# Dense-up experts streamed through four buffers instead of two, three parts in two steps, gates multiplied with tokens innermost

## The chip, the cores and the metric

The kernel runs on one core of one Trainium2 chip. The metric is the device time of one execution in microseconds; lower is better. All data is float32.

## The reference, cut to what matters

Two transformer blocks run one after the other over 256 tokens of 2048 channels. Each ends in a PEER layer: every token picks, in each of 8 heads, its 16 best of 16384 experts (128 x 128 keys), each expert being one row of a down table and one row of an up table.

```python
u_sel = jnp.take(expert_down, ib, axis=0)
act = jnp.einsum('tkd,td->tk', u_sel, hb)
w = gb * jax.nn.gelu(act, approximate=False)
v_sel = jnp.take(expert_up, ib, axis=0)
return jnp.einsum('tk,tkd->td', w, v_sel)
```

The second block has the same layer under other names (`u_tab`, `v_tab`). Everything else (norms, attention, state-space layer, recurrent layer) is not touched by the change.

## The kernel before

Each block has a first part (projections, attention and so on) and an expert phase. The expert phase of a layer computes the same sum over experts in two ways at once. The 128 first keys are ranked by how much the tokens want them. For the 32 most wanted keys (DENSE) all 128 experts of the key are computed for all tokens as dense matrix products. All other chosen experts are fetched row by row with indirect DMAs; rows that belong to a dense key get an index out of bounds and are skipped.

**The gathered stream** sets the order of the phase. A layer has 16 units (UNITS: 2 token tiles x 8 heads) of 16 experts (TOPK), so 256 fetches of down rows and 256 of up rows, each of up to 128 rows of 8 KB. GpSimd issues them (`gathers`, `fetch` at L633) into a ring of eight slots in `big`, up and down in turn; each waits until its slot was used (`slot_free`). Place 2n-16 is the up fetch of step n and place 2n-15 the down fetch. VectorE makes the dot product of each down fetch with its tokens (`row_dot`, L2002), ScalarE the gelu of a unit, and TensorE the weighted sum of each up fetch (`row_sums`, L1065, eight instructions a step). A step n is one dot (unit n // 16) and one row sum (of the unit before). There are 272 steps: the first 16 have no row sum, and steps 256 to 271 have no dot. Before the row sums of a unit, the weights have to be made from its last dot (`row_gelu` L1459, `spread_weights`, `turn_weights` L1019, `weight_blocks` L2021).

**The dense work** is woven into these steps by hand, in `expert_products` on TensorE and `peer_units` on ScalarE and VectorE:
- Down products: `down_quarter` (L989), weights of 1 MB a key through two buffers `sdn` in columns 12288 to 16383 of `wring`; up to step 99. `dense_gelu` writes the result to `dense_w`, columns 0 to 8191 of `wring`, stored as key, then token.
- Gates, steps 101 to 168 (`GATE_AT`): one-hot matrices of eight tokens a batch, from VectorE (L2060) and ScalarE (L1442, L1445), are multiplied (L1042), copied (L1454) and turned (L1053). The one-hots and the copy lie in columns 8192 to 9983 of `wring`. `take_gates` (L2070, on VectorE, 16 a layer) multiplies 16 tokens' gates into `dense_w`. It counts on `gate_evac`.
- Up products, from step 169 (`FIRST_UP`): 128 parts a layer (4 quarters of the 2048 channels x 32 keys). A part is 2 matmuls of 128x128 by 128x512, seen in the profile as 4 instructions (`up_part`, L1006). `up_part_at(n)` says how many parts are done before step n. SP streams the tables in buffers of four parts: four DMAs of 256 KB each (L525) into `sup`, two buffers in the columns of `sdn`. The first two wait for the last down product, each later one for the product two buffers ago.
- After each quarter (32 parts) VectorE adds the two sums to x (`add_dense`, L2042) at the step in which `up_part_at` reaches the quarter's end; TensorE's first part of the next quarter waits for that (`du_evac`), as both use the banks `dense_out`.

In a step TensorE issues first the row sum, then the down quarters or up parts. After the row sums of a token tile VectorE adds them to x in four pieces (L2033).

After the expert phase of the first layer SP waits for all up products (`sup_used`) and then fills the eight slots of `wring` with the first weights of the second block (`fill`, L471); the second block's first products are L699. After the second layer it stores the output.

Two constants made by GpSimd for the second block are announced by semaphores of their own (`inv_ready`, `causal_ready`), and earlier constants by `consts_ready`.

```python
def quarter_at(n):
    return min(4 + max(n - TOPK, 0) * 3 // 2, 4 * DENSE)
GATE_AT = {101 + 2 * i: i for i in range(GATE_N)} | {136 + 2 * i: GATE_N + i for i in range(GATE_N)}
FIRST_UP = 169
dense_w = wring[:, 0:DENSE * T].rearrange("p (r n) -> p r n", r=DENSE)
```

Of the kernel before, what the change touches and what calls it, by code (L numbers as in the profile page):

```python
# [14 lines left out]
ds = bass.ds  # L15

P = 128
# [22 lines left out]
GRP = P // TOK_G  # L40
RING = 8
GATHERS = 2 * UNITS * TOPK
DENSE = 32
# [84 lines left out]
FIRST_UP = 169  # L128

# [5 lines left out]
def up_part_at(n):  # L135
    return min(max(n - FIRST_UP, 0) * 4 // 3, 4 * DENSE)


def two_blocks(nc, a, out):

    ctx = ExitStack()
    with ctx:
# [3 lines left out]
        def sem(name):  # L146
            return ctx.enter_context(nc.semaphore(name))


        wring = sb("wring", SLOTS * SLOT)  # L150
# [119 lines left out]
        sup_full = [sem(f"dense_up_full{b}") for b in range(2)]  # L270
# [17 lines left out]
        inv_ready = sem("inv_freq_ready")  # L288
# [16 lines left out]
        causal_ready = sem("causal_ready")  # L305
# [71 lines left out]
        sup = wring[:, 12288:16384].rearrange("p (b r c) -> p b r c", b=2, r=4)  # L377
# [86 lines left out]
        def _(sp):  # L464
# [40 lines left out]
            def dense_experts(layer, r_pq, down_t, up_t):  # L505
# [10 lines left out]
                for m in range(DENSE):  # L516
                    b, n = m % 2, layer * DENSE + m
                    if m < 2:
                        sp.wait_ge(sdn_used, (layer + 1) * DENSE)
                    else:  # L520
                        sp.wait_ge(sup_used, n - 1)
                    for j in range(4):
                        c, r = divmod(4 * m + j, DENSE)
                        key = sp.value_load(dense_u[0:1, r:r + 1], min_val=0, max_val=NKEY - 1)  # L524
                        sp.dma_start(sup[:, b, j, :], up_t[c][ds(key, 1)].rearrange("r p c -> (r p) c")).then_inc(  # L525
                            sup_full[b], 16)
# [38 lines left out]
        def _(pool):  # L565
# [107 lines left out]
            pool.sem_inc(inv_ready, 1)  # L673
# [6 lines left out]
            pool.sem_inc(causal_ready, 1)  # L680
# [5 lines left out]
        def _(pe):  # L686
# [307 lines left out]
            def up_part(layer, i):  # L994
# [8 lines left out]
                if r % 4 == 0:  # L1003
                    pe.wait_ge(sup_full[m % 2], 64 * (layer * (DENSE // 2) + m // 2 + 1))
                for t in range(NT):
                    mm = pe.matmul(dense_out[t][:, :], dense_w[:, r, t * P:(t + 1) * P], sup[:, m % 2, r % 4, :],  # L1006
                                   start=(r == 0), stop=(r == DENSE - 1))
# [609 lines left out]
        def _(v):  # L1617
# [446 lines left out]
            def take_gates(layer, b):  # L2064
# [4 lines left out]
                w = dense_w[:, :, b * 16:(b + 1) * 16].rearrange("p r n -> p n r")  # L2069
                v.tensor_tensor(w, gate_bank[:, 0:16 * DENSE].rearrange("p (n r) -> p n r", r=DENSE), w,  # L2070
# [67 lines left out]
            v.wait_ge(inv_ready, 1)  # L2138
# [167 lines left out]
            v.wait_ge(causal_ready, 1)  # L2306
# [65 lines left out]
```

## Time and profile before

| what | value |
|---|---|
| runs | 4087.33, 4100.92, 4101.37 us |
| median | 4100.92 us |
| the profiled execution | 4092.09 us |
| its span | 4090.4 us |
| TensorE / VectorE / ScalarE / GpSimd busy | 82% / 59% / 20% / 40% |
| moved by DMA | 1066.64 MB |

PE is TensorE's matmuls, PEld its weight loads, DVE VectorE, ACT ScalarE, POOL GpSimd, SP the engine that issues loads; PEq, SPq and so on are their queues of instructions. Times in a profile are counted from the start of the span. DMA is the mean busy share of the 16 DMA engines; by the way it is taken it can come out a little over 1. q0 is the queue of GpSimd's indirect fetches, q1 that of SP's loads. In a row of a timeline the first number is the start, the second the length; in brackets stands how long the engine was idle before, and what ended it. "Share" behind a DMA queue is the time its packets took, as a share of 16 engines over the window.

### The profile page before, as it was taken

To read this page: it belongs to the slowest core of one execution; us is meant where nothing else is said; L and a number is where in the kernel's file an instruction comes from. 1 tells how busy PE (TensorE), PEld (TensorE's weight loads), DVE (VectorE), ACT (ScalarE), POOL (GpSimd) and SP (SyncE) were. 2 spreads that over 40 slices of the span, in tenths; PEclk is the share of its full clock that TensorE was granted. 3 is DMA by queue.
4 is the path that set the end of the run, shared out by engine and by line. 5 is a ranking of instruction groups with operands and counts; after the bars stand their busy time and mean duration, and the time that the engine had idled before them with its cause. 6 is when DMAs were issued, how large, how long until landed. Compare 5 with 4: busy or idle time off the path is not lost. (4 is left out here: it accounts for less than half of the span.)

```text
span 4090.4 us, 41049 instructions
## 1 busy us (share of the span) xinstructions
PE 3345.4 (82%) x13955; PEld 1701.1 (42%) x13955; DVE 2393.0 (59%) x4239; ACT 835.3 (20%) x1964; POOL 1627.5 (40%) x1133
## 2 busy tenths in 40 slices
PE   8998998999888787446888889888888874568888
PEld 6343434444765453112222258456755541112222
DVE  3887885410197778976555322511877788765553
ACT  1222224300111003663000012221101126640000
POOL 0000000000066566688656400000566666887564
PEclk9999999999999898677988999979989986679989
DMA  6343432343389999899999863413899988999998
GB/s 220 107 126 102 125 114 93 103 144 124 133 312 372 374 369 350 306 339 364 356 395 384 340 207 103 144 62 124 301 357 373 365 337 282 329 325 382 377 373 338
DMA packets 317005, 1066.64 MB, mean 261 GB/s; under 512 B 95634, under 2 KB 104674, under 8 KB 215906
## 3 DMA queue, kind: packets, MB, share of 16 engines
q0 software_dynamic: 147456, 717.84, 46.2%
q1 hardware_dynamic: 134240, 335.05, 23.1%
q10 hardware_dynamic: 35120, 11.33, 1.2%
q8 instruction: 105, 1.72, 0.2%
q14 instruction: 84, 0.69, 0.0%
HBM read 1417.99 MB, written 2.10 MB: 347 GB/s over the span
## 5 line engine op out<-in xcount | busy, mean ns | idle before, releaser
L2002 DVE CUSTOM_DVE_ANT_0 sc<-big,hs 128x2048 f32<-128x2048 f32 x512 | 1174.3, 2294 | 623.5 <-DMA big<-in_peer_down,sc 296.3
L699 PE MATMUL bank<-wring,ht 128*128 128x512 f32 (+1 forms) x1792 | 793.0, 601 | 2.4 <-ACT ht L1231 1.7
L1065 PE MATMUL bank<-big,sc 128*32 128x512 f32 x4096 | 648.5, 719 | 96.3 <-DVE sc L2021 53.5
L1006 PE MATMUL bank<-wring 128*128 128x512 f32 x1024 | 536.3, 660 | 87.1 <-DMA wring<-in_dense_up 82.0
L633 POOL DMA_INDIRECT big<-in_peer_up,sc x256 | 400.4, 1564 | 310.3 <-PE bank L1065 148.4
L989 PE MATMUL bank<-ht,wring 128*128 128x256 f32 x2048 | 522.1, 408 | 0.9 <-ACT wring L1420 0.9
L699 PEld LDWEIGHTS bank<-wring,ht 128*128 128x128 f32 x1792 | 342.4, 194 | 421.4 <-issue 415.6
L633 POOL DMA_INDIRECT big<-in_peer_v,sc x256 | 393.8, 1538 | 290.2 <-PE bank L1065 157.6
L989 PEld LDWEIGHTS bank<-ht,wring 128*128 128x128 f32 x2048 | 400.5, 202 | 212.8 <-issue 157.3
L633 POOL DMA_INDIRECT big<-in_peer_u,sc x256 | 406.2, 1587 | 190.6 <-DVE sc L1976 92.4
L633 POOL DMA_INDIRECT big<-in_peer_down,sc x256 | 401.0, 1567 | 194.1 <-DVE sc L1976 92.3
L1006 PEld LDWEIGHTS bank<-wring 128*128 128x128 f32 x1024 | 192.4, 204 | 434.9 <-issue 314.5
L1042 PE MATMUL bank<-wring 128*32 128x128 f32 x1024 | 61.5, 382 | 244.3 <-ACT wring L1445 146.6
L1065 PEld LDWEIGHTS bank<-big,sc 128*32 128x32 f32 x4096 | 100.8, 121 | 366.2 <-issue 213.1
L641 POOL MEMSET sc<- 128x128 f32 x2 | 0.4, 205 | 612.4 <-DVE hs L1638 612.4
L949 PE MATMUL bank<-ht,wring 128*128 128x256 f32 x1024 | 230.1, 380 | 1.4 <-ACT ht L1231 1.4
L595 POOL TENSOR_TENSOR sc<-big,cn 128x128 f32<-128x128 f32 x32 | 15.0, 498 | 530.2 <-DMA big<-in_ssm_c_im 530.2
L1459 ACT ACTIVATE sc<-sc 128x16 f32<-128x16 f32 x32 | 6.9, 215 | 973.0 <-DVE sc L2002 973.0
L1445 ACT ACTIVATE wring<-wring,sc 128x128 f32<-128x128 f32 x512 | 204.0, 481 | 2.1
L949 PEld LDWEIGHTS bank<-ht,wring 128*128 128x128 f32 x1024 | 190.6, 190 | 25.8 <-ACT ht L1231 1.9
L1442 ACT ACTIVATE wring<-cn,sc 128x128 f32<-128x128 f32 x512 | 156.3, 389 | 81.3 <-PE bank L1042 41.4
L1042 PEld LDWEIGHTS bank<-wring 128*32 128x32 f32 x1024 | 34.1, 144 | 325.9 <-ACT wring L1445 193.7
(376 smaller groups left out, 2981.4 us busy)
## 6 DMA issues: line engine op xcount, KB each, us to landing
wring<-in_w_in SPq DMA_DIRECT2D x84, 1024.0 KB, 5.5
wring<-in_dense_down SPq DMA_DIRECT2D x64, 1024.0 KB
wring<-in_dense_up SPq DMA_DIRECT2D x256, 256.0 KB
wring<-in_w_out SPq DMA_DIRECT2D x32, 1024.0 KB, 5.0
wring<-in_w_attn_o SPq DMA_DIRECT2D x16, 1024.0 KB, 5.0
wring<-in_peer_w_query SPq DMA_DIRECT2D x16, 1024.0 KB, 4.7
wring<-in_peer_w_q SPq DMA_DIRECT2D x16, 1024.0 KB, 4.8
wring<-in_glu_w_a SPq DMA_DIRECT2D x8, 1024.0 KB, 4.9
```

Of the source, the lines that this page charges most:

```text
L595: pool.tensor_tensor(b_pad[:, d, part], b_st[:, part, d].unsqueeze(2).broadcast_to([P, PAIRS, 2, 16]), mask_b.unsqueeze(1).unsqueeze(3).br ...
L633: pool.indirect_dma_start(out=gslot[:, m % RING, :], out_offset=None, in_=table[0], in_offset=bass.IndirectOffsetOnAxis(ap=index, axis=0), ...
L699: mm = pe.matmul(dense_bank[2 * pair + t][:, 0:w_cols], lhs[:, k, t * P:(t + 1) * P], wslot[:, b, kk * w_cols:(kk + 1) * w_cols], start=(k ...
L949: mm = pe.matmul(dense_bank[i % 4][:, 0:T], wslot[:, b, k * P:(k + 1) * P], hT[:, k, :], start=(k == 0), stop=(k == KD - 1))
L989: mm = pe.matmul(bank[:, (r % 2) * T:(r % 2 + 1) * T], sdn[:, r % 2, k * P:(k + 1) * P], hT[:, k, :], start=(k == 0), stop=(k == KD - 1), ...
L1006: mm = pe.matmul(dense_out[t][:, :], dense_w[:, r, t * P:(t + 1) * P], sup[:, m % 2, r % 4, :], start=(r == 0), stop=(r == DENSE - 1))
L1042: mm = pe.matmul(bank[32 * q:32 * q + 32, col:col + P], hot_a[:, j, :], hot_b[:, j, :], start=True, stop=True, skip_group_check=True)
L1065: mm = pe.matmul(acc_bank[j][32 * q:32 * q + 32, :], w_blocks[:, u % 2, g, :], gslot[:, m % RING, q * 512:(q + 1) * 512], start=(u % PH == ...
L1442: ins = act.activation(hot_b[:, i, :], iota_t[:, 0:P], ACT.Abs, scale=-1.0, bias=i2[i])
L1445: ins = act.activation(hot_b[:, i, :], hot_b[:, i, :], ACT.Relu, scale=minus[i], bias=gate[i])
L1459: act.activation(sub(rGE)[:, b * TOPK:(b + 1) * TOPK], sub(rAC)[:, b * TOPK:(b + 1) * TOPK], ACT.Gelu).then_inc(gelu_ready, 1)
L2002: v.tensor_tensor_reduce(dot_out, gslot[:, m % RING, :], h[:, u // PH, :], 1.0, 0.0, ALU.mult, ALU.add, sub(rAC)[:, i:i + 1]).then_inc(dot ...
```

## The change

The dense-up stream gets four buffers of a megabyte. The two new ones lie where keys' scores, one-hots and gates had been (columns 8192 to 12287 of `wring`); their first loads wait for the last gates (`gate_evac`), and each later load for the product four buffers ago. The up products run at three parts for two steps instead of four for three, from the same first step, so they are finished before step 255 instead of 265; the adds to x follow the same function. `take_gates` walks key, then token (contiguous in `dense_w`, strided by 32 elements in the PSUM bank of the gates) instead of token, then key (contiguous in the bank, strided by 256 elements in `dense_w`). Two semaphores are folded into `consts_ready`, which is then awaited at 2 and 3.

```diff
@@ -126,6 +126,7 @@
...
 FIRST_UP = 169
+SUPS = 4
 
...
@@ -133,7 +134,7 @@
...
 def up_part_at(n):
-    return min(max(n - FIRST_UP, 0) * 4 // 3, 4 * DENSE)
+    return min(max(n - FIRST_UP, 0) * 3 // 2, 4 * DENSE)
 
...
@@ -267,7 +268,7 @@
...
         sdn_used = sem("dense_down_used")
-        sup_full = [sem(f"dense_up_full{b}") for b in range(2)]
+        sup_full = [sem(f"dense_up_full{b}") for b in range(SUPS)]
         sup_used = sem("dense_up_used")
...
@@ -285,7 +286,6 @@
...
         rope_loaded = sem("rope_loaded")
-        inv_ready = sem("inv_freq_ready")
         ang_ready = sem("angles_ready")
...
@@ -302,7 +302,6 @@
...
         qk2_ready = sem("qk2_ready")
-        causal_ready = sem("causal_ready")
         hd_copied = sem("head_copied")
...
@@ -374,7 +373,7 @@
...
         sdn = wring[:, 12288:16384].rearrange("p (b c) -> p b c", b=2)
-        sup = wring[:, 12288:16384].rearrange("p (b r c) -> p b r c", b=2, r=4)
+        sup = [wring[:, lo:lo + 2048].rearrange("p (r c) -> p r c", r=4) for lo in (12288, 14336, 8192, 10240)]
         hot_b = wring[:, 8192:8192 + GATE_T * P].rearrange("p (n c) -> p n c", n=GATE_T)
...
@@ -514,15 +513,17 @@
...
                 for m in range(DENSE):
-                    b, n = m % 2, layer * DENSE + m
+                    b, n = m % SUPS, layer * DENSE + m
                     if m < 2:
                         sp.wait_ge(sdn_used, (layer + 1) * DENSE)
+                    elif m < SUPS:
+                        sp.wait_ge(gate_evac, (layer + 1) * GRP)
                     else:
-                        sp.wait_ge(sup_used, n - 1)
+                        sp.wait_ge(sup_used, n - SUPS + 1)
                     for j in range(4):
...
                         key = sp.value_load(dense_u[0:1, r:r + 1], min_val=0, max_val=NKEY - 1)
-                        sp.dma_start(sup[:, b, j, :], up_t[c][ds(key, 1)].rearrange("r p c -> (r p) c")).then_inc(
+                        sp.dma_start(sup[b][:, j, :], up_t[c][ds(key, 1)].rearrange("r p c -> (r p) c")).then_inc(
                             sup_full[b], 16)
...
@@ -670,14 +671,14 @@
...
             st.wait()
-            pool.sem_inc(inv_ready, 1)
+            pool.sem_inc(consts_ready, 1)
 
...
                                            fill=-HUGE, base=0, pattern=[[-1, P]], channel_multiplier=1))
-            pool.sem_inc(causal_ready, 1)
+            pool.sem_inc(consts_ready, 1)
             popularity_constants(1)
...
@@ -1001,9 +1002,9 @@
...
                 if r % 4 == 0:
-                    pe.wait_ge(sup_full[m % 2], 64 * (layer * (DENSE // 2) + m // 2 + 1))
+                    pe.wait_ge(sup_full[m % SUPS], 64 * (layer * (DENSE // SUPS) + m // SUPS + 1))
                 for t in range(NT):
-                    mm = pe.matmul(dense_out[t][:, :], dense_w[:, r, t * P:(t + 1) * P], sup[:, m % 2, r % 4, :],
+                    mm = pe.matmul(dense_out[t][:, :], dense_w[:, r, t * P:(t + 1) * P], sup[m % SUPS][:, r % 4, :],
                                    start=(r == 0), stop=(r == DENSE - 1))
...
@@ -2066,8 +2067,8 @@
...
                     v.wait_ge(dd_evac, (layer + 1) * (DENSE // 2))
-                w = dense_w[:, :, b * 16:(b + 1) * 16].rearrange("p r n -> p n r")
-                v.tensor_tensor(w, gate_bank[:, 0:16 * DENSE].rearrange("p (n r) -> p n r", r=DENSE), w,
+                w = dense_w[:, :, b * 16:(b + 1) * 16]
+                v.tensor_tensor(w, gate_bank[:, 0:16 * DENSE].rearrange("p (n r) -> p r n", r=DENSE), w,
                                 ALU.mult).then_inc(gate_evac, 1)
...
@@ -2135,7 +2136,7 @@
...
             v.wait_ge(rope_loaded, 16 * 5)
-            v.wait_ge(inv_ready, 1)
+            v.wait_ge(consts_ready, 2)
             st.link(v.tensor_copy(pos_f, pos_i))
...
@@ -2303,7 +2304,7 @@
...
             branch_to_x(0, 2)
-            v.wait_ge(causal_ready, 1)
+            v.wait_ge(consts_ready, 3)
             v.sem_inc(nm2_ready, 2)
...
```

## Rows read from the trace of the kernel before

**Rows 1.** The page: span, busy shares, PE and DMA in 40 slices.

```profile
span 4090.4 us, 41049 instructions
...
PE 3345.4 (82%) x13955; PEld 1701.1 (42%) x13955; DVE 2393.0 (59%) x4239; ACT 835.3 (20%) x1964; POOL 1627.5 (40%) x1133
...
PE   8998998999888787446888889888888874568888
...
DMA  6343432343389999899999863413899988999998
```

**Rows 2.** Windows: us, busy by engine, granted clock, DMA share, GB/s.

```profile
1600.00:1750.00 150.00, 73.00 (x564) 26.05 (x564) 129.48 (x258) 103.10 (x280) 105.26 (x64) 0.69 0.87 313
1900.00:2312.00 412.00, 339.00 (x1170) 103.95 (x1162) 211.30 (x198) 1.08 (x5) 270.88 (x177) 0.90 0.98 381
2312.00:2360.00 48.00, 41.30 (x178) 12.33 (x178) 11.53 (x19) 0.22 (x1) 8.89 (x9) 0.93 0.71 256
3646.00:4043.00 397.00, 331.43 (x1170) 102.59 (x1170) 211.70 (x198) 1.08 (x5) 266.47 (x178) 0.92 0.98 378
4043.00:4085.00 42.00, 39.67 (x178) 12.30 (x178) 11.20 (x18) 0.21 (x1) 8.89 (x9) 0.96 0.79 280
```

**Rows 3.** Groups by line, 1900 to 2312, then 3646 to 4043.

```profile
L1006 PE MATMUL bank<-wring 128*128 128x512 f32 x464 | 246.0, 667 | 41.6 <-DMA wring<-in_dense_up 40.2 <-DVE xs L2042 1.2 <-issue 0.2
L2002 DVE CUSTOM_DVE_ANT_0 sc<-big,hs 128x2048 f32<-128x2048 f32 x88 | 202.0, 2295 | 196.4 <-DMA big<-in_peer_down,sc 186.0 <-issue 10.0 <-DVE xs L2042 0.3
...
L1065 PE MATMUL bank<-big,sc 128*32 128x512 f32 x696 | 101.5, 658 | 29.7 <-DVE sc L2021 17.6 <-DMA big<-in_peer_up,sc 12.1
...
L1006 PE MATMUL bank<-wring 128*128 128x512 f32 x464 | 240.2, 653 | 41.3 <-DMA wring<-in_dense_up 37.7 <-DVE xs L2042 3.7
...
L1065 PE MATMUL bank<-big,sc 128*32 128x512 f32 x696 | 99.9, 648 | 25.1 <-DMA big<-in_peer_v,sc 16.3 <-DVE sc L2021 8.6
```

**Rows 4.** Timeline of PE at the end of each layer.

```profile
2314.08 1.06 PE L1065 MATMUL bank<-big,sc 128*32 128x512 f32 x8 [0.85 <-DVE sc L2021]
...
2330.07 1.98 PE L1006 MATMUL bank<-wring 128*128 128x512 f32 x4
...
2352.84 6.21 PE L1065 MATMUL bank<-big,sc 128*32 128x512 f32 x56
...
4078.20 6.21 PE L1065 MATMUL bank<-big,sc 128*32 128x512 f32 x56
```

**Rows 5.** DMA queues, 2312 to 2352, then 4043 to 4080: packets, MB, share.

```profile
q0 software_dynamic: 1593, 8.00, 54.1%
q1 hardware_dynamic: 1165, 2.12, 15.8%
...
q0 software_dynamic: 1630, 8.08, 58.6%
q1 hardware_dynamic: 1152, 2.10, 17.2%
```

**Rows 6.** Timeline: next weights issued, first used; the four smaller loads (DMA view).

```profile
2352.94 15.01 SPq L471 DMA_DIRECT2D wring<-in_w_in  x8
...
2380.34 20.01 PE L699 MATMUL bank<-wring,ht 128*128 128x512 f32 x46 [0.69 <-ACT ht L1231]
...
wring<-in_w_in SPq DMA_DIRECT2D x4, 640.0 KB, 17.5
```

**Rows 7.** DMA queues, 1602 to 1612 us, both with work.

```profile
q0 software_dynamic: 663, 2.84, 70.4%
q1 hardware_dynamic: 678, 1.24, 32.4%
```

**Rows 8.** Lines L2070, L2042 (min/median/max ns), and one boundary.

```profile
L2070 DVE TENSOR_TENSOR wring<-bank,wring x32: 1178/1222/1268, 1624.9 to 3647.0; 128x512 f32<-128x512 f32 x32
...
L2042 DVE TENSOR_TENSOR xs<-bank,xs x16: 680/684/692, 2020.4 to 4078.9; 128x512 f32<-128x512 f32 x16
...
2246.86 0.30 PEld L1006 LDWEIGHTS bank<-wring 128*128 128x128 f32 x2 [1.29 <-DVE xs L2042]
```

## Prediction

> **What bounds the kernel now.** I read the page first: the span, the busy shares, and the slices of DMA [rows 1]. TensorE is busy for 82% of the span, yet in the two expert phases (slices 12 to 23 and 29 to 40) its digits fall to 4 to 8 while the DMA digits stand at 8 and 9, except in the last slice of each phase. So I cut the phases into stages [rows 2]. The first half of the gates stage (1600 to 1750 us) has DMA at 0.87. The dense-up stage (1900 to 2312, and 3646 to 4043 in the second layer) has DMA at 0.98 with PE busy 339 of 412 us. The end of each layer (2312 to 2360, 4043 to 4085) has DMA at 0.71 and 0.79 only, with PE busy nearly throughout. In the dense-up stage bytes set the pace; at the end of a layer TensorE does, and the DMA engines idle. Then I read who waits in the dense-up stage [rows 3]: VectorE waits 196 us, 186 of them for gathered rows, and PE waits 41.6 us ahead of L1006, 40.2 of them for dense-up data, and 29.7 ahead of L1065. Busy and waiting together, 339.0 + 41.6 + 29.7 = 410.3 us, fill the stage: PE has 71 us to spare, all of it waits. There are 88 dots in 412 us, so one step (one row sum, one dot, two gathers) takes 4.68 us.
>
> The end of a layer is in [rows 4]. Step 256's row sum starts at 2314.08, after the last dot and its weights; from there steps carry no dot and one gather each, but dense parts run on to step 264. Each step is a row sum of 1.06 us and one or two parts at up to 1.98 us each, so the row sums, whose data is there, queue behind dense products. When the last part is issued, seven row sums run off in 6.21 us: 0.89 us each. That pile is the proof that here PE's order, not data, holds the end back. Layer two ends alike, at 4078.20 + 6.21 = 4084.41.
>
> **The change part by part.** At 3/2 parts a step the 128 parts end in step 254 instead of 264; before, 116 parts lay ahead of step 256 (L1006 x464, four instructions a part). Nothing of work or bytes goes away. Twelve parts move ahead of step 256.
>
> *The tail.* Without parts it lasts as long as its gathers take. The gather queue still has 8.00 MB to bring after 2312 and 8.08 MB after 4043, at 54.1% of 40 us and 58.6% of 37 us [rows 5]: 21.6 and 21.7 us of full DMA. I add 2.1 us for two last row sums. Layer one then ends its row sums at 2312 + 23.7 = 2335.7 instead of 2359.05, a gain of 23.4; layer two at 4043 + 23.8 = 4066.8 instead of 4084.41, a gain of 17.6. PE would need 16 x 0.89 = 14 us, so it no longer binds.
>
> *The bytes moved ahead.* The dense queue's share of those tails, 15.8% of 40 and 17.2% of 37 us [rows 5], is carried in a stage that DMA bounds: +6.3 and +6.4 us.
>
> *Two more buffers.* They take no byte away. What they can give is the DMA's idle 2% of the dense-up stages, 8.2 and 7.9 us [rows 2]: with a megabyte or two ahead, the dense queue fills moments in which the ring of gathers waits for PE or VectorE. Bounds 0 and 8 us a layer. The idle moments also arise where both are stuck, so I take 3 each, nearer to 0. The third and fourth loads wait on SP for the last gates, at about step 169. SP has nothing else queued behind that wait but the same stream, and before it waited there for the first product anyway, so the wait costs nothing; it needs VectorE's last L2070, which is done before PE may start parts.
>
> *The next block's weights, first layer only.* SP starts the eight first loads of the second block (L471) when the last part is done: at 2352.94 before, just as the parts end [rows 6], now in step 255, in the middle of the tail. They were hidden: PE's first product on them starts at 2380.34 after 0.69 us of wait, and that for ScalarE [rows 6], so an earlier start buys nothing, while they now share the engines with the tail's gathers. The nearest row for both queues backlogged is 1602 to 1612: gathers at 70.4%, dense loads at 32.4% [rows 7]. 21.6 us of gathers at 70.4% take 30.7 us: +9. Bounds: 0, and 18 us if all 6.8 MB (four loads of a megabyte and four of 640 KB, [rows 6]) went ahead at the stage's 381 GB/s. I take 9.
>
> *Adds to x.* The last two adds of dense sums (0.686 us each, [rows 8]) move from the tail into VectorE's step 255, after the last dot and before the weights on which step 256 waits. ScalarE's gelu runs beside them, so of the 1.37 us I take +1 each layer. The quarter boundary 31/32 gets worse: parts 31 and 32 both fall in PE's step 190, while VectorE's add comes after dot 191. Before, the boundary fell in the same step on both, and the waits were short ([rows 8]: a part waited 1.29 us for L2042). Now PE waits for a step (4.68), a dot (2.29) and the adds (1.37) and half a step for the order of gathers (2.3), less its row sum and part 31 (1.06 + 1.72): about 8 us, once a layer. It delays the release of one gather slot; the eight-slot ring and the dense loads waiting cover most. Bounds 0 and 8; I take +2. The other boundaries (63/64, 95/96) stay aligned.
>
> *Gates.* L2070 takes 1.222 us for 128x512 against 0.686 for the contiguous product of the same shape out of PSUM (L2042) [rows 8]. If the whole difference goes, VectorE gets back 16 x 0.54 = 8.6 us a layer. Where it is bound, from 1600 to 1750 (129 busy of 150), lie about six of the sixteen: 3.2 us. Later the gather queue and ScalarE's chain of one-hots bind. Only one side becomes contiguous: writes and reads in SBUF run in 64-byte stretches, and the read of PSUM now jumps 128 bytes. Bounds: 3 us lost to 8.6 gained; I take 2 gained. The Trainium skill (SBUF — State Buffer, "Door 1: The DMA port swizzle") speaks against it: it gives PSUM lines of only 8 bytes and says that non-contiguous PSUM patterns are slow, for matmuls at least. If that held for this read the term would be 0 or a loss, and the sum 4 us or more worse. It also gives SBUF lines of 16 bytes, by which the old form with its 1 KB jumps was the slow one; no row separates the two sides.
>
> *Semaphores* folded into one counter, with higher thresholds: the POOL work comes in the same order, 0.
>
> **Sum.** Layer one: -23.4 + 6.3 - 3 + 9 + 1 + 2 - 2 = -10.1. Layer two: -17.6 + 6.4 - 3 + 1 + 2 - 2 = -13.2. Together -23 us against this profiled execution, whose span is 4090.40 and whose own time 4092.09: 4069. The median of the runs shown, 4100.92, is 8.8 us above that execution. A median of new runs compares with a median, so I put it at 4077, and 2 us lower at 4075 for the relief of PE's waits for dense data, most of which only swaps with waits for gathers.
>
> **The rivals.** *A, more comes out* (0.20). The dense queue fills all idle DMA (8 instead of 3 a layer), the next block's loads take their share late (0 instead of 9), the boundary costs 0. For it: both queues together reach 102.8% in [rows 7]. Against: the shares there. -23 - 10 - 9 - 4 = -46: 4055.
>
> *B, nearly nothing* (0.17). The first layer's tail is given back to the 6.8 MB (18 instead of 9), the gates' op stays (+4), the idle stays (+6): -23 + 19 = -4, 4097. That the change does not do what it says belongs here: the tail could stay as long as it is if the ring of gathers set it by its own round trips.
>
> *C, slower: PE becomes the bound of the dense-up stage* (0.12). Its parts grow from 116 to 128: 246.0 x 128/116 = 271.4 us [rows 3], with row sums 101.5: 373 us. If all 71 us of waits survive, the stage takes 444 instead of 412 us; in layer two, PE's 331.4 busy [rows 2] grows by 240.2 x 12/116 = 24.8, with 41.3 + 25.1 = 66 us of waits: 422 instead of 397. That is +32 and +25 in place of the terms +6.3 - 3 and +6.4 - 3: 50 more on the sum, -23 + 50 = +27: 4128. It decides from the point where a step takes longer than about 4.85 us: the tails' gain less the next block's loads and the adds, 41 - 9 - 2 = 30 us, over twice 86 steps is 0.17. Against: over half of the waits, 40.2 us, are for the very loads that get deeper buffers, and a wait for data shrinks as PE gets slower. For: TensorE's granted clock is 0.90 here, and 17.6 us of its waits are for weights, which no buffer helps.
>
> **Chances and numbers.** Forecast 0.51, A 0.20, B 0.17, C 0.12. 0.5% is 20.5 us, about what a measurement of this kernel can tell from no change. The forecast at -26 lies near that bound; with its terms' bounds it reaches from -45 to -5, and some three quarters of it lie beyond 20.5: 0.39, with A 0.59 faster. The rest of it and B, 0.29, are no change. C is 0.12 slower. The range takes in A with the gates' op at its best (4045) and, above, B and those cases of C in which up to some seven eighths of the waits survive: 4045 to 4110.
>
> **What would show it.** L1006's last instruction before the last dot, and L1065 in the tail waiting for gathers instead of running off 56 at once: the tail step. First row sum of the tail to the last: 22 us in layer two, 30 in layer one. L471's first load some 5 us before the tail, and 32 MB of dense loads inside the dense-up stage with DMA at 0.99 or more. L2070 near 0.7 us says the PSUM jump is free; at 1.2, that SBUF was never the cause. One wait of L1006 for L2042 of some 8 us a layer. The prediction is wrong if the step from 170 to 254 goes over 4.85 us (C), or if the tail stays at 40 us with DMA idle.

## Result: 0.3% faster, less than half of the forecast, and the profile after

The changed kernel takes 4084.86 us (median of 10 runs, 4076.32 to 4096.04) against 4100.85 (median of 10, 4076.62 to 4105.58) for the kernel before, run beside it. The medians lie 16.0 us apart, the means of the same runs 12.8. The ratio of the runs is 0.9971 with an interval of 0.9959 to 0.9984: 12 us less, between 7 and 17, and so within 0.5%. The profiled execution took 4080.97 us, its span is 4079.2; against 4092.09 and 4090.4 before, that is 11.1 us less. The forecast on the same basis was 23.3 us less (10.1 and 13.2).

In the listing after, the lines named so far moved by one: L1007 is the dense-up product (L1006), L1066 the row sum (L1065), L2003 the dot (L2002), L2043 the add of a dense sum (L2042), L2071 the gates (L2070), L700 the next block's first product (L699); only the load of its weights moved the other way, to L470 (L471).

The page of the kernel after, to be held against [rows 1]:

```profile
span 4079.2 us, 41049 instructions
...
PE 3332.4 (82%) x13955; PEld 1696.0 (42%) x13955; DVE 2375.1 (58%) x4239; ACT 835.6 (20%) x1964; POOL 1625.1 (40%) x1133
...
DMA  6343432343389999899999953413799988899998
```

The same instructions, the same busy shares: nothing of work went. So the stages have to be compared. Windows of the kernel after, dense-up stage and layer end of each layer (columns as in [rows 2]):

```profile
1897.00:2314.00 417.00, 348.36 (x1218) 110.94 (x1210) 209.65 (x197) 1.08 (x5) 268.93 (x178) 0.93 0.98 380
2314.00:2353.00 39.00, 25.05 (x130) 3.78 (x130) 10.61 (x19) 0.22 (x1) 9.77 (x10) 0.65 1.02 397
3640.00:4042.00 402.00, 344.30 (x1218) 110.04 (x1218) 210.31 (x197) 1.08 (x5) 253.69 (x176) 0.94 0.97 375
4042.00:4073.00 31.00, 21.36 (x130) 4.15 (x130) 10.69 (x19) 0.22 (x1) 10.85 (x11) 0.74 0.90 358
```

The stage grew by five us (412 to 417, 397 to 402 in these round windows), with the same DMA share as before, 0.98 and 0.97. The layer ends shrank. In layer one the DMA engines, 0.71 busy before [rows 2], are full to the end: the tail now hangs on transfers. In layer two they are 0.90 busy, not full, and TensorE is only 21.36 of 31 us busy: neither is the bound all the way. TensorE's granted clock in the tails fell from 0.93 and 0.96 to 0.65 and 0.74, between its two levels of 1.2 and 2.4 GHz; it had been waiting between its row sums, and it waits for gathers anyway.

Exact lengths come from four instants in each trace: the start of the row sum of step 101, that of step 169, the end of the last dot, and the end of the last row sum. Layer one | layer two, in us:

| kernel | gates, step 101 to 169 | dense-up, step 169 to last dot | last dot to last row sum |
|---|---|---|---|
| before | 290.2 \| 289.6 | 412.2 \| 396.4 | 47.1 \| 41.5 |
| after | 287.8 \| 287.8 | 417.6 \| 402.2 | 39.3 \| 31.2 |
| e1_hold | 287.9 \| 288.0 | 414.7 \| 401.7 | 28.5 \| 29.8 |
| e2_two_buffers | 289.9 \| 282.4 | 430.5 \| 418.9 | 40.7 \| 35.0 |
| e3_slow_rate | 287.2 \| 282.9 | 418.2 \| 405.2 | 40.3 \| 39.6 |
| e4_aligned | 291.4 \| 290.7 | 415.5 \| 402.3 | 39.6 \| 33.1 |
| f1_late_add | 292.9 \| 292.2 | 415.8 \| 400.8 | 27.9 \| 28.5 |
| f2_stores_last | 290.1 \| 288.1 | 413.6 \| 404.2 | 28.0 \| 30.2 |
| f3_gates_alone | 290.2 \| 286.2 | 415.9 \| 397.9 | 49.4 \| 46.0 |
| f4_early_third | 290.4 \| 285.7 | 417.5 \| 404.5 | 28.1 \| 28.6 |
| g1_last_unit_whole | 291.4 \| 285.9 | 421.9 \| 412.3 | 38.7 \| 38.9 |

After less before: gates -2.4 and -1.8, dense-up +5.4 and +5.8, end -7.8 and -10.3. Together -11.1, all of the 11.1 us. The table also shows how much a stage moves from one execution to the next. The gates stage with the new walk reads 287 to 293 and 282 to 292 us, so 2 us there can't be read from one trace. The dense-up stage has a mean of 415.8 and 402.6 us over the six kernels that keep four buffers and the faster rate with the gathers of before (after, e1, e4, f1, f2, f4), against 414.1 and 397.1 over the two with the old stream (before, f3): +1.7 and +5.5. The ends of the four kernels that hold the next weights back (e1, f1, f2, f4) agree within 0.6 and 1.6 us; those of before and f3, which differ only in the gates, lie 2.3 and 4.6 apart.

The kernel after, groups by line in its two dense-up stages (as [rows 3]), and under them one row of the waits of the first:

```profile
L1007 PE MATMUL bank<-wring 128*128 128x512 f32 x512 | 257.5, 641 | 12.4 <-DVE xs L2043 12.4
...
L1066 PE MATMUL bank<-big,sc 128*32 128x512 f32 x696 | 99.5, 646 | 48.7 <-DMA big<-in_peer_up,sc 32.2 <-DVE sc L2022 16.4
...
L1007 PE MATMUL bank<-wring 128*128 128x512 f32 x512 | 253.9, 633 | 10.5 <-DVE xs L2043 10.5
...
L1066 PE MATMUL bank<-big,sc 128*32 128x512 f32 x696 | 99.0, 642 | 37.2 <-DMA big<-in_peer_v,sc 20.0 <-DVE sc L2022 17.0
```

```profile
PE bank L1007 <- DVE xs L2043: 12.4, 3, 6.7
```

The 40.2 and 37.7 us of waits for dense-up data are gone altogether. The waits for gathered up rows grew from 12.1 and 16.3 to 32.2 and 20.0 us, and the waits for the add of a quarter from 1.2 and 3.7 to 12.4 and 10.5 us, 6.7 of them at one place. All of PE: 257.5 + 12.4 + 99.5 + 48.7 = 418.1 us of a stage of 417. It has 61 us of waits left, so it isn't the bound.

DMA queues of the kernel after in the two layer ends, 2314 to 2353 and 4042 to 4073 (as [rows 5]), and in the last six us, 4067 to 4073:

```profile
q0 software_dynamic: 1873, 9.71, 61.4%
q1 hardware_dynamic: 3568, 5.76, 40.4%
...
q0 software_dynamic: 1862, 9.26, 74.2%
q1 hardware_dynamic: 288, 1.84, 15.9%
...
DMA  9494937363635533251512992229411101000000
...
q0 software_dynamic: 151, 0.75, 29.9%
q1 hardware_dynamic: 48, 0.26, 18.8%
```

Full DMA for the gathers: 61.4% of 39 us = 23.9, and 74.2% of 31 = 23.0 us; the forecast had 21.6 and 21.7. SP's queue takes 40.4% of 39 = 15.8 us in layer one, 15.9% of 31 = 4.9 in layer two. In the last six us of the tail the share of the DMA engines falls step by step (a digit is 0.15 us), while gathered rows are still to come.

The layer-one end is not the same all through. Its queues from 2314 to 2344, and from 2347 to 2353:

```profile
q0 software_dynamic: 1685, 8.95, 73.4%
q1 hardware_dynamic: 1696, 3.34, 29.2%
...
q1 hardware_dynamic: 1484, 1.86, 91.2%
q0 software_dynamic: 39, 0.16, 6.9%
```

For 30 us gathers and weights share the engines nearly as in [rows 7]. In the last six us the engines are full with weights, and the last row sum waits for the 0.16 MB of gathers that are left.

The timeline of the kernel after: SP's loads and the add, the pile at the start of the tail, the last row sum, the next product; then the end of layer two, with the first store:

```profile
2308.08 18.85 SPq L470 DMA_DIRECT2D wring<-in_w_in  x5
...
2313.94 1.28 DVE L2043 TENSOR_TENSOR xs<-bank,xs 128x512 f32<-128x512 f32 x2
...
2317.38 5.37 PE L1066 MATMUL bank<-big,sc 128*32 128x512 f32 x32 [0.85 <-DVE sc L2022]
...
2352.27 1.06 PE L1066 MATMUL bank<-big,sc 128*32 128x512 f32 x8 [0.54 <-DMA big<-in_peer_up,sc]
...
2374.34 11.00 PE L700 MATMUL bank<-wring,ht 128*128 128x512 f32 x25 [0.69 <-ACT ht L1232]
...
4043.42 0.35 SPq L556 DMA_DIRECT2D out<-xs  x1
...
4045.46 9.12 PE L1066 MATMUL bank<-big,sc 128*32 128x512 f32 x56 [0.85 <-DVE sc L2022]
...
4072.18 1.07 PE L1066 MATMUL bank<-big,sc 128*32 128x512 f32 x8 [1.13 <-DMA big<-in_peer_v,sc]
```

The pile of 56 that stood at the end of each layer [rows 4] is gone from there: the row sums whose data is there run off at the start of the tail (32 instructions in layer one, 56 in layer two), and the last row sum comes alone, after a wait for gathers. That much is as forecast. SP issues the next block's weights at 2308.08, ahead of the tail. The last row sum of layer one ends at 2353.3, the next product starts at 2374.34: 21.0 us later, as before (2359.05 to 2380.34, 21.3). The early weights bought nothing.

The line of the gates in the kernel after (minimum, median, maximum in ns):

```profile
L2071 DVE TENSOR_TENSOR wring<-bank,wring x32: 677/685/693, 1623.4 to 3640.4; 128x512 f32<-128x512 f32 x32
```

### The profile page after: what moved, and what is told of

It reads as the page before. It is cut to its first block and busy times, and to the rows that moved or that the text cites. A ratio compares the mean times of both kernels' runs of the same rounds, so it can differ in the third digit from the quotient of the medians.

```text
span 4079.2 us, 41049 instructions
## 1 busy us (share of the span) xinstructions
PE 3332.4 (82%) x13955; PEld 1696.0 (42%) x13955; DVE 2375.1 (58%) x4239; ACT 835.6 (20%) x1964; POOL 1625.1 (40%) x1133
## 5 line engine op out<-in xcount | busy, mean ns | idle before, releaser
L2003 DVE CUSTOM_DVE_ANT_0 sc<-big,hs 128x2048 f32<-128x2048 f32 x512 | 1174.5, 2294 | 651.3 <-DMA big<-in_peer_down,sc 331.5
L700 PE MATMUL bank<-wring,ht 128*128 128x512 f32 (+1 forms) x1792 | 792.1, 600 | 2.4 <-ACT ht L1232 1.7
L1066 PE MATMUL bank<-big,sc 128*32 128x512 f32 x4096 | 662.4, 733 | 153.6 <-DVE sc L2022 61.3
L1007 PE MATMUL bank<-wring 128*128 128x512 f32 x1024 | 511.4, 637 | 22.9 <-DVE xs L2043 22.9
L634 POOL DMA_INDIRECT big<-in_peer_up,sc x256 | 421.3, 1646 | 262.0 <-PE bank L1066 128.3
L990 PE MATMUL bank<-ht,wring 128*128 128x256 f32 x2048 | 517.9, 405 | 1.2 <-ACT wring L1421 0.9
L700 PEld LDWEIGHTS bank<-wring,ht 128*128 128x128 f32 x1792 | 341.9, 194 | 420.8 <-issue 414.9
L634 POOL DMA_INDIRECT big<-in_peer_v,sc x256 | 403.1, 1575 | 256.3 <-PE bank L1066 122.0
L990 PEld LDWEIGHTS bank<-ht,wring 128*128 128x128 f32 x2048 | 397.1, 201 | 212.2 <-issue 156.4
L634 POOL DMA_INDIRECT big<-in_peer_u,sc x256 | 387.7, 1514 | 224.0 <-DVE sc L1977 92.4
L634 POOL DMA_INDIRECT big<-in_peer_down,sc x256 | 387.7, 1514 | 222.2 <-DVE sc L1977 92.3
L1007 PEld LDWEIGHTS bank<-wring 128*128 128x128 f32 x1024 | 189.8, 199 | 355.8 <-issue 327.6
L1066 PEld LDWEIGHTS bank<-big,sc 128*32 128x32 f32 x4096 | 101.5, 122 | 430.8 <-issue 168.7
L950 PE MATMUL bank<-ht,wring 128*128 128x256 f32 x1024 | 230.1, 380 | 1.4 <-ACT ht L1232 1.4
L714 PE MATMUL bank<-ht,wring 128*128 128x256 f32 x768 | 166.4, 379 | 0.7 <-ACT ht L1232 0.7
```

The source lines that it names most:

```text
L634: pool.indirect_dma_start(out=gslot[:, m % RING, :], out_offset=None, in_=table[0], in_offset=bass.IndirectOffsetOnAxis(ap=index, axis=0), ...
L700: mm = pe.matmul(dense_bank[2 * pair + t][:, 0:w_cols], lhs[:, k, t * P:(t + 1) * P], wslot[:, b, kk * w_cols:(kk + 1) * w_cols], start=(k ...
L714: mm = pe.matmul(dense_bank[2 * g + c // 2][:, (c % 2) * T:(c % 2 + 1) * T], wslot[:, b, kk * 512 + c * P:kk * 512 + (c + 1) * P], rhs[:, ...
L950: mm = pe.matmul(dense_bank[i % 4][:, 0:T], wslot[:, b, k * P:(k + 1) * P], hT[:, k, :], start=(k == 0), stop=(k == KD - 1))
L990: mm = pe.matmul(bank[:, (r % 2) * T:(r % 2 + 1) * T], sdn[:, r % 2, k * P:(k + 1) * P], hT[:, k, :], start=(k == 0), stop=(k == KD - 1), ...
L1066: mm = pe.matmul(acc_bank[j][32 * q:32 * q + 32, :], w_blocks[:, u % 2, g, :], gslot[:, m % RING, q * 512:(q + 1) * 512], start=(u % PH == ...
```

## The experiments

The e kernels ran on one chip and the f kernels on another, each beside the kernel before there (medians 4093.74 of 26 runs and 4095.81 of 23); g1 is a single execution on a third, where a single one of before took 4079.72. The theory: a stage that bytes pace plus a tail that bytes end. Its rivals stand in each expectation. All edits are on the changed kernel unless said otherwise.

**e1_hold: the next block's weights and the first store later.**

```diff
                 sp.wait_ge(sup_used, DENSE * (layer + 1))
+                if layer == 0:
+                    sp.wait_ge(x_rows, 28)
...
-            sp.wait_ge(x_rows, 48)
-            sp.dma_start(out[0, 0:P, :], x[:, 0, :]).then_inc(out_done, 16)
             for j in range(4):
+                if j == 3:
+                    sp.dma_start(out[0, 0:P, :], x[:, 0, :]).then_inc(out_done, 16)
                 sp.wait_ge(x_rows, 48 + 4 * (j + 1))
```

> The changed kernel, but SP waits with the second block's first weights until three quarters of the last row sums of layer one are added to x, and stores the first tile of the output only after the third quarter of layer two. Theory 1 (the tails are bound by bytes, and 6.8 MB of weights and 1 MB of output now share them): from the end of the last dot to the end of the last row sum, 39 us in layer one falls to 30 to 32, and 31 us in layer two to 26 to 28; the whole is 10 to 13 us faster than the changed kernel, ratio to before about 0.994. Theory 2 (the ring's round trips and unevenly loaded DMA engines set the tail): both tails stay within 2 us, ratio as the changed kernel's, 0.997.

Measured: 4070.09 us, 0.9931 of before (0.9909 to 0.9954), against 0.9971 for the change alone. Its DMA queues from 2316 to 2345, the end of layer one:

```profile
q0 software_dynamic: 1796, 9.18, 81.7%
q1 hardware_dynamic: 246, 0.50, 6.4%
```

and its timeline there:

```profile
2341.89 57.34 SPq L470 DMA_DIRECT2D wring<-in_w_in  x13
...
2343.43 1.07 PE L1067 MATMUL bank<-big,sc 128*32 128x512 f32 x8 [0.77 <-DMA big<-in_peer_up,sc]
...
2366.79 33.39 PE L701 MATMUL bank<-wring,ht 128*128 128x512 f32 x85 [0.69 <-ACT ht L1233]
```

The end of layer one shrinks from 39.3 to 28.5 us: the weights in the tail had cost 10.9 us, more than the 7 to 9 of theory 1. (Taken over all: 39.3 and 39.6 in after and e4_aligned, 27.9 to 28.5 in the four kernels that hold the weights.) And holding them back until 2341.89 costs next to nothing: the next product starts 22.3 us after the last row sum ends (2344.5 to 2366.79) instead of 21.0, and it still waits last for ScalarE. In layer two the end went from 31.2 to 29.8 with the first store moved back, less than the 3 to 5 us of theory 1 and within the scatter of such ends.

**e2_two_buffers: the faster rate without the new buffers.**

```diff
-SUPS = 4
+SUPS = 2
```

> The changed kernel with two dense-up buffers instead of four, the rate of 3/2 and the gates' form kept. Theory 1 (the dense-up stage is bound by bytes, and buffers only move waits): the stage from the first part to the last dot stays within 4 us a layer of the changed kernel's 417 and 402, L1007's waits for dense data come back with 40 us and those of L1066 for gathered rows go down; ratio to before 0.996 to 0.999. Theory 2 (the buffers are what makes 3/2 possible): waits for dense data of over 60 us a layer, TensorE becomes the bound, the stage is 10 us or more longer a layer, ratio over 1.001.

Measured: 4118.97 us, 1.0054 (1.0033 to 1.0075): slower than before. Its dense-up products from 1896 to 2327, and the windows of both stages:

```profile
L1007 PE MATMUL bank<-wring 128*128 128x512 f32 x510 | 272.6, 673 | 64.0 <-DMA wring<-in_dense_up 62.8 <-issue 0.8 <-DVE xs L2043 0.4
```

```profile
1896.00:2327.00 431.00, 359.06 (x1208) 114.58 (x1209) 211.12 (x198) 1.29 (x6) 268.70 (x174) 0.90 0.95 364
3648.00:4067.00 419.00, 354.01 (x1218) 111.32 (x1218) 210.27 (x199) 1.08 (x5) 276.69 (x176) 0.93 0.95 359
```

PE waits 62.8 us for dense-up data, more than before (40.2), and the DMA share falls to 0.95: the stages take 13 and 17 us more than with four buffers. This is rival C of the prediction, in the kernel that lacks half of the change. The buffers gave no idle DMA back in the changed kernel, but without them the rate of three parts in two steps loses more than its tail brings.

**e3_slow_rate: four buffers at the rate of before.**

```diff
-    return min(max(n - FIRST_UP, 0) * 3 // 2, 4 * DENSE)
+    return min(max(n - FIRST_UP, 0) * 4 // 3, 4 * DENSE)
```

> The changed kernel at four parts in three steps as before, four buffers and the gates' form kept. Theory 1 (the gain is the tail, paid for with bytes moved ahead; buffers give nothing): the stage is 6 us shorter a layer than the changed kernel's, the tails are as before, 47 and 41 us; the whole lies 4 to 5 us below before by the gates' form alone, ratio 0.998 to 0.9995. Theory 2 (buffers relieve TensorE and let DMA run fuller): the stage falls below before's 412 and 397 by 5 us or more a layer, ratio 0.997 or less.

Measured: 4092.51 us, 1.0001 (0.9984 to 1.0017): no gain. SP's queue in its first stage, 1894 to 2312:

```profile
q1 hardware_dynamic: 17280, 31.46, 20.4%
```

and PE near the end of layer one:

```profile
2345.63 6.21 PE L1066 MATMUL bank<-big,sc 128*32 128x512 f32 x56
```

The stage brought 31.46 MB of dense loads; the kernel before brought 29.34 MB in 1900 to 2312. With four buffers the last loads are on chip before the last dot though their products come after it, so the stage is as long as with the faster rate (418.2 and 405.2 us), and the pile of 56 is back at the end. Neither theory had that stage: the first put it 6 us shorter than the changed kernel's. So the two halves of the change do different things: the buffers by themselves move the bytes ahead, at a cost, and the rate moves the products, which empties the tail of them. A gain from the buffers alone didn't come.

**e4_aligned: no part 32 in the step of part 31.**

```diff
-    return min(max(n - FIRST_UP, 0) * 3 // 2, 4 * DENSE)
+    i = min(max(n - FIRST_UP, 0) * 3 // 2, 4 * DENSE)
+    return i - 1 if i > 1 and i % DENSE == 1 else i
```

> The changed kernel, but a step that would end one part into the next quarter ends at the quarter instead, so part 32 waits for step 191. Theory 1 (the wait of 6.7 us at part 32 delays row sums and the release of slots): L1007's waits for L2043 fall from 12.4 and 10.5 us a layer to under 6, and 1 to 3 us a layer come back; ratio about 0.9965. Theory 2 (the ring of eight absorbs it): the waits go and the stage stays within 1 us, ratio 0.997.

Measured: 4083.14 us, 0.9969 (0.9953 to 0.9984), the same as the change. Groups by line, 1909 to 2325:

```profile
L1008 PE MATMUL bank<-wring 128*128 128x512 f32 x512 | 256.6, 640 | 4.4 <-DVE xs L2044 4.4
...
L1067 PE MATMUL bank<-big,sc 128*32 128x512 f32 x696 | 99.2, 643 | 53.3 <-DMA big<-in_peer_up,sc 37.0 <-DVE sc L2023 16.2
```

The wait for the add fell from 12.4 to 4.4 us, the wait ahead of row sums rose from 48.7 to 53.3, and the sum of both from 61.1 to only 57.7. The boundary costs PE 8 us of waiting and the kernel nothing that can be seen; a gain of 1 or 2 us a layer, as its first theory has it, would not show in these runs.

**f1_late_add: the last add of dense sums behind the last weights (on e1_hold).**

```diff
-                            if up_part_at(n - 1) < DENSE * (c + 1) <= up_part_at(n):
+                            at = n - 2 if n == 257 else n
+                            if up_part_at(at - 1) < DENSE * (c + 1) <= up_part_at(at) and n != 255:
                                 add_dense(layer, c)
```

> The kernel that holds the next weights and the output back (e1_hold), and VectorE's last two adds of dense sums move from step 255 to step 257, behind the weights of the last unit. Theory 1 (those adds lie on the path to the first row sum of the tail): the gap from the end of the last dot to that row sum falls from 3.4 to 2.1 us in both layers, ratio 0.9925. Theory 2 (the gathers of the tail are late anyway, so an earlier start only waits for rows): the gap falls, the end does not move, ratio 0.9931 as for e1_hold.

Measured: 4074.34 us, 0.9941 (0.9923 to 0.9959), not told apart from e1_hold (0.9931). Its timeline at the start of the tail of layer one:

```profile
2318.80 0.08 DVE L2004 DVE_READ_ACCUMULATOR2_ANT sc<- 128x1 f32 x1
...
2321.05 1.28 DVE L2044 TENSOR_TENSOR xs<-bank,xs 128x512 f32<-128x512 f32 x2
2321.19 2.79 PE L1067 MATMUL bank<-big,sc 128*32 128x512 f32 x12 [0.85 <-DVE sc L2023]
```

Step 256's row sum comes 2.3 us after the last dot instead of 3.4, as wanted, and the end comes 27.9 and 28.5 us after it instead of 28.5 and 29.8. What ends last there is the gathers.

**f2_stores_last: all stores behind the last row sum (weights held as in e1_hold).**

```diff
-            sp.wait_ge(x_rows, 48)
+            sp.wait_ge(x_rows, 64)
             sp.dma_start(out[0, 0:P, :], x[:, 0, :]).then_inc(out_done, 16)
             for j in range(4):
-                sp.wait_ge(x_rows, 48 + 4 * (j + 1))
```

> As e1_hold, but every store of the output waits for the last add to x, so no store shares layer two's tail. Theory 1 (the stores' bytes lengthened the tail, and e1_hold took only 0.8 us of them out): from the end of the last dot to the end of the last row sum 29.7 us falls to 25 to 27. Theory 2 (the tail ends raggedly, with the most loaded DMA engines): it stays at 29 or more, and in both cases the stores behind it cost 4 to 6 us at the end.

Measured: 4079.28 us, 0.9966 (0.9951 to 0.9982). Its DMA from 4031.5 to 4061.7, then 4055 to 4061:

```profile
DMA  9489989699999999999999999999998653110000
...
GB/s 391 163 185 369 380 228 206 250 336 347 402 413 380 380 402 391 391 423 423 391 434 380 467 402 412 402 423 445 380 412 347 261 228 130 65 54 22 22 0 0
...
q0 software_dynamic: 1843, 9.15, 78.2%
...
q0 software_dynamic: 107, 0.57, 22.6%
```

With no store in the tail, the end of layer two is 30.2 us after the last dot, against 31.2 with stores (and 29.8 in e1_hold). So the stores ran for the most part in engine time that nothing else wanted. What they cost can't be read closer than 1 to 3 us: the two kernels with the early first store end at 31.2 and 33.1 (after, e4), the four without it at 28.5 to 30.2. Behind the last row sum the stores are paid in full: the span ends 11.8 us after it instead of 6.0, and the kernel loses most of what e1_hold had gained (0.9966 against 0.9931). Gathers keep the DMA busy for 78.2% of 30.2 = 23.6 us; 6.6 us are idle, of which 77% of the last six us make 4.6. The rest lies at the start (163 to 250 GB/s), where PE waits for the weights of the last unit and has yet to free slots. The last fetch was issued at 4047.35 and landed at 4060.50, so the thin end isn't one of fetches issued too late.

**f3_gates_alone: only the walk of the gates (on the kernel before).**

```diff
-                w = dense_w[:, :, b * 16:(b + 1) * 16].rearrange("p r n -> p n r")
-                v.tensor_tensor(w, gate_bank[:, 0:16 * DENSE].rearrange("p (n r) -> p n r", r=DENSE), w,
+                w = dense_w[:, :, b * 16:(b + 1) * 16]
+                v.tensor_tensor(w, gate_bank[:, 0:16 * DENSE].rearrange("p (n r) -> p r n", r=DENSE), w,
```

> The kernel before with only the gates' product changed: key, then token, so contiguous in SBUF and strided in PSUM. Theory 1 (VectorE is bound in the first half of the gates stage): the product takes 0.69 instead of 1.22 us, steps 101 to 168 are 2 to 3 us shorter a layer, ratio 0.9985 to 0.9995. Theory 2 (the gathers' bytes bound that stage too): the product is as short, the stage does not change, ratio 1.000.

Measured: 4091.73 us, 0.9985 (0.9971 to 1.0): 0 to 12 us, with 6 in the middle. The operation:

```profile
L2070 DVE TENSOR_TENSOR wring<-bank,wring x32: 678/686/693, 1619.6 to 3645.6; 128x512 f32<-128x512 f32 x32
```

The 1222 ns [rows 8] became 686. The gates stage shrank by 0.0 and 3.4 us in this execution, while the layer ends, which the edit doesn't touch, grew by 2.3 and 4.6: the sum can't be placed by stage. The runs agree with the 2 us a layer that were forecast, with nothing, and with anything up to three times as much. So between the two theories on the stage they don't decide.

**f4_early_third: the third buffer before the gates are done (on f1_late_add).**

```diff
-        sup = [wring[:, lo:lo + 2048].rearrange("p (r c) -> p r c", r=4) for lo in (12288, 14336, 8192, 10240)]
+        sup = [wring[:, lo:lo + 2048].rearrange("p (r c) -> p r c", r=4) for lo in (12288, 14336, 10240, 8192)]
...
-                    elif m < SUPS:
+                    elif m == 2:
+                        sp.wait_ge(stage_ready, (layer + 1) * UNITS)
+                    elif m == 3:
                         sp.wait_ge(gate_evac, (layer + 1) * GRP)
```

> As f1_late_add, but the third dense-up buffer lies where the last eight units' scores were and is loaded once those are used, some 40 steps before the gates end, in a stretch in which DMA stands at 0.75 to 0.95. Theory 1 (a megabyte moved out of a stage bound by bytes into one with room is worth its time): dense loads inside the dense-up stage fall by 1 MB, that stage is 2 to 3 us shorter a layer and the gates stage the same; ratio 0.001 below f1_late_add. Theory 2 (the gates stage has no room, or the rows of the ring run out at once): gates stage longer by as much, same ratio.

Measured: 4066.51 us, 0.9931 (0.9912 to 0.9949). SP's queue in its first stage, 1901 to 2319:

```profile
q1 hardware_dynamic: 16704, 30.42, 19.9%
```

A megabyte less is loaded in the stage (30.42 for 31.46 MB), yet the stages are no shorter (417.5 and 404.5 us), and the interval overlaps those of e1_hold and f1_late_add. Whether the earlier load gains anything stays open.

**g1_last_unit_whole: no skipped rows in the last unit (on f2_stores_last).** All rows of the last unit are fetched, those of dense keys too, with weight 0.

```diff
-                st.link(v.scalar_tensor_tensor(sub(rIM), sub(rFL), float(SKIP), sub(rIX), ALU.mult, ALU.add))
+                st.link(v.scalar_tensor_tensor(sub(rIM), sub(rFL), float(SKIP if u < UNITS - 1 else 0), sub(rIX), ALU.mult,
+                                               ALU.add))
```

> As f2_stores_last (no stores in the tail), but the last unit fetches all its rows, those of dense keys too; their weights are zero, so nothing else changes. Every fetch of the tail is then 1.05 MB and every DMA engine has the same rows to bring. Theory 1 (the ragged end of layer two, 22.6% of DMA in the last 6 us, comes from skipped rows falling unevenly on the engines): more bytes, but a sharp end: DMA over 80% in the last 6 us before the last row sum's data is there, and idle time at the end under 1.5 us. Theory 2 (the end is one of round trips: the last fetches are issued too late or finish one by one for another reason): DMA falls off over 5 us or more here too.

Measured in one execution: 4102.29 us, longer for its bytes (13.65 MB of gathers in the end of layer two, against 9.16 in f2_stores_last). The last six us of its gathers, 4081.2 to 4087.2:

```profile
DMA  3636363635233332323230301010101010100000
...
q0 software_dynamic: 91, 0.63, 25.1%
```

The theory was that skipped rows load the 16 DMA engines unevenly, so that the last fetch waits for the fullest. Theory 1 wanted a share of over 80% there. With every row fetched it is 25.1%; in f2_stores_last it is 28.9% over the same six us up to the start of the last row sum (4054.5 to 4060.5; the 22.6% above are taken to half a microsecond past it). That is the same ragged end, and the theory fell. Late issue is not the cause either: the last fetch was issued at 4070.13 and landed at 4087.12. What makes the DMA engines run dry before the last rows are there stays open.

## Why the prediction missed: by its own steps

The time of 4084.86 us lies inside the range. But the case that came is "within 0.5%", to which the prediction gave 0.29, and not "faster", to which it gave 0.59. The forecast gain of 26 us is outside the measured interval of 7 to 17.

**What bounds the stages: right.** DMA paces the dense-up stage, 0.98 and 0.97 busy before and after, and PE's order held the layer ends: the pile of 56 left the end. (One reading is off and changes nothing: the DMA digits of [rows 1] stand at 8 in the last slices of both phases too; it is the windows of [rows 2] that show the drop.)

**Gates: the operation right, the gain not told apart from none.** -2 each; f3_gates_alone gives 6 us for both layers, between 0 and 12. The read of PSUM at a stride of 128 bytes takes 685 ns, the contiguous add L2043 of the same shape 684 (the prediction wrote 0.686 us for it). By the word of the Trainium skill (SBUF — State Buffer, "Door 1: The DMA port swizzle") on PSUM's short lines and matmuls, carried over to this read, the term would have been 0 or a loss; the trace does not agree for a VectorE read. That SBUF's 1 KB jumps were the slow side agrees with the rule on lines of 16 bytes in the same section of the Trainium skill, and f3_gates_alone shows it, as the walk is its only edit.

**The dense-up stage: near in the sum, its small parts not seen.** +6.3 - 3 + 2 was forecast; +5.4 and +5.8 came in the profiled execution, +1.7 and +5.5 in the means. The 3 us of idle DMA that the buffers were to fill can't be seen: the shares stayed 0.98 and 0.97, and a share of 0.99 was named as the sign. The 2 us for the boundary can't either; the wait was forecast at 8 us and is 6.7 at its longest, and e4_aligned took 8 us of it away without a gain that shows. So two small terms of opposite sign left no trace, and that the sum still came near owes something to their cancelling. e3_slow_rate adds what the prediction had not seen: the bytes are moved ahead by the buffers, whatever the rate.

**Rival C: held unlikely, and it did not come.** PE has 61 us of waits left, the parts take 641 ns instead of 667, not 271.4 but 257.5 us in layer one, and a step takes 417.6 / 88 = 4.75 us, below 4.85. e2_two_buffers shows the rival where its condition holds.

**The step that failed: the tail, a term with the right mechanism and the wrong size.** "It lasts as long as its gathers take", 21.6 and 21.7 us of full DMA and 2.1 for two row sums, with 9 for the weights in layer one and 1 for the adds: 33.7 and 24.8 us from the last dot to the last row sum. Measured: 39.3 and 31.2. These 5.6 and 6.4 us are nearly the whole miss (12.0 of 12.2). They come in these parts, as far as single executions can tell them apart:
- *Weights of the next block*, layer one: 10.9 us by e1_hold, not 9. The shares of [rows 7] were a fair guide. But the step asked only whether the term is paid, not whether it must be: e1_hold got it back with one wait.
- *More gathers left*: 23.9 and 23.0 us of full DMA, not 21.6 and 21.7, as 9.71 and 9.26 MB were left behind the last dot, not 8.00 and 8.08 [rows 5]. The amount was read from one execution and taken as fixed. How much of the difference the change makes is not shown: f3_gates_alone, whose dense-up stream is that of before, has 9.65 and 8.47 MB left, and the four kernels that hold the weights have 8.3 to 9.2. What is plain is that layer one has most where the weights start six us ahead of the last dot (9.71 here, 9.76 in e4_aligned).
- *DMA that isn't full*: bytes over bandwidth is a lower bound. In f2_stores_last, without weights or stores, 6.6 of 30.2 us are idle, 4.6 of them in the last six. The forecast had 2.1 + 1 = 3.1 for all that isn't gathers: 3.5 too few.
- *The store of the first tile*, at 4043.42, was overlooked: SP waited for the adds that moved ahead, and so stores a megabyte in the tail. It takes engine time (4.9 us with the smaller stores) and some 1 to 3 us of the kernel's.

Layer two: 1.3 + 3.5 + 1 to 3, of 6.4. Layer one: 1.9 + 2.3, of 5.6, with 1.4 left for a ragged end. The ragged end is there too, but from 2347 on the weights run in its idle engine time (91.2% against 6.9% for the gathers), so a part of it stands in the 10.9 us of the weights. These sums close within the scatter of one execution and no better.

**Rival B** (4097) and the forecast (4075) have the measured 4085 between them. Of B's three conditions one held, that the idle DMA of the stages stays; the gates' operation did shrink, and the weights cost 11 us, not 18.

## What to carry to other kernels

Where a tail is to hang on transfers instead of an engine's order, price it as bytes left plus a ragged end (here 6.6 us of idle in 30), and read the bytes left from more than one execution: for the same stream they were 8.0 MB in one and 9.65 in another. Ask of each queue what the change lets start earlier (here the next block's weights and a store) and whether anyone waits for it; if nobody does, hold it back: one wait on SP brought 10.9 us in the traces, the whole change 11.1. But the stores of f2_stores_last, which the end of the kernel does wait for, cost 5.8 us when they were held. Deeper buffers and a faster rate are one edit: each alone (with the new walk of the gates) gave nothing or a loss (1.0001 and 1.0054), together 0.9971, and with the held loads 0.9931.

## What the runs showed of the hardware

- A VectorE product of 128x512 float32 with its PSUM operand at a stride of 128 bytes takes 685 ns, as with a contiguous one; with its SBUF operand and result at a stride of 1 KB it took 1222 ns [rows 8].
- When the gathers run out after some 25 us of full DMA, the 16 DMA engines aren't busy to the end: over the six us up to the start of layer two's last row sum q0 takes 28.9% of them in f2_stores_last (rows skipped) and 25.1% in g1_last_unit_whole (none skipped), though the last fetch was issued 13 and 17 us before it landed. The cause is not settled.
- Two queues with work shared the engines 73.4% to 29.2% from 2314 to 2344 in the tail of layer one (gathered rows of up to 8 KB against weight loads), with a total of 1.03; [rows 7] has 70.4% to 32.4% for dense loads. The 61.4% and 40.4% of the whole tail include its last nine us, in which the gathers run dry.
